# Layer 1's attention in nine steps of full row tiles, eight heads by sixteen frames

## The edit

- A step of the attention is now two tiles of 128 rows (the eight heads of a key head by 16 frames), with 256 keys for each. The 140 query frames are padded in front to 144: 18 tiles, nine steps. Where the 256 keys begin comes from a register, one of five offsets laid out per core by the host.
- The values of each of the five windows are copied into place by ScalarE.
- The halves of keys and queries are swapped by a product with a permutation matrix on TensorE. VectorE multiplies by cosine and sine and adds the key's; GpSimd adds the queries' and writes the copies for the low product.
- The keys of the core's own frames go to the score operand by ScalarE and VectorE, no longer through a DMA. Scores rotate through three PSUM banks, and the products with the values come one place earlier.

```diff
-NQ1 = N1 // 2
 KEYS1 = N0 + C_CACHE
-V1_BLOCKS = [(0, 66), (66, 128), (194, 128)]
-O_BLOCKS = [[(0, 66, 0), (66, 128, 1), (194, 64, 2)], [(66, 128, 1), (194, 128, 2), (N0, C_CACHE, None)]]
-O_KEYS = [(0, 258), (66, KEYS1)]
+O_F = 16
+O_PAD = -N1 % O_F
+NQ1 = N1 + O_PAD
+O_N = NQ1 // O_F
+O_W = 256
+O_TILES = [(g, f) for g in range(C_KV) for f in range(O_N)]
+O_STEPS = [O_TILES[2 * i:2 * i + 2] for i in range(O_N)]
+O_SHARE = (0, 0, 1, 1, 2, 3, 3, 4, 4)
+O_V = O_SHARE[-1] + 1
...
-        q2T = inside("q2T", [P, KT, N1])
-        kd = inside("kd", [P, C_KV, KEYS1])
-        v1 = inside("v1", [P, 3, P])
-        vc1 = inside("vc1", [P, P])
-        E2 = inside("E2", [NQ1, E2_N, 2, 384])
-        PT = inside("PT", [P, 2, 3, 2, NQ1])
+        q2T = inside("q2T", [P, KT, NQ1])
+        kd = inside("kd", [P, C_KV, C_CACHE])
+        v1 = inside("v1", [P, 4, 2, P])
+        v1f = inside("v1f", [P, O_V, 2, P])
+        E2 = inside("E2", [P, E2_N, 2, O_W])
+        PT = inside("PT", [P, 2, 4, P])
...
+        def by_frames(odd, t):
+            return q2T[HALVES[odd], t].rearrange("p (f c) -> p f c", c=O_F)
+        def by_group(tile, q):
+            g0, g1 = (g for g, _ in O_STEPS[q])
+            return tile[:, 0:2] if g0 != g1 else tile[:, g0:g0 + 1].to_broadcast([P, 2])
...
-                if i == NB - 1:
-                    sp.wait_ge(S("r_add"), RK1 + 1)
-                    for g in range(C_KV):
-                        for half in (0, 64):
-                            sp.dma_start(kd[half:half + 64, g, 0:N0], K1[64 * g:64 * g + 64, :]).then_inc(S("kd"), 16)
...
+            for c in range(4):
+                last = nc.gpsimd.tensor_copy(swap[:, 32 * c:32 * c + 32], ident[:, 32 * (c ^ 1):32 * (c ^ 1) + 32])
+            last.then_inc(S("swap"), 1)
...
+            pool.wait_ge(S("k1_rope"), 2)
+            pool.dma_start(out["k1"], K1[:, :]).then_inc(S("st"), 16)
             for t in range(KT):
-                rope(RQ1 + t)
-            pool.wait_ge(S("r_add"), RK1 + 1)
-            pool.dma_start(out["k1"], K1[:, :]).then_inc(S("st"), 16)
-            pool.wait_ge(S("v1_ev"), 2)
-            pool.dma_start(out["v1"], v1[:, 1:3, :]).then_inc(S("st"), 16)
-            for q, (t, i) in enumerate(O_STEPS):
-                n = O_KEYS[i][1] - O_KEYS[i][0]
+                pool.wait_ge(S("q_sin"), t + 1)
+                tt(q2T[:, t, O_PAD:NQ1], rt[:, t % 2, 0:N1], zs[:, t % 2, 0:N1], ALU.add).then_inc(S("q_rope"), 1)
+                pool.wait_ge(S("q_rope"), t + 1)
+                for odd in range(2):
+                    nc.gpsimd.tensor_copy(q2m[0:64, t // 4, :, odd, t % 4], by_frames(odd, t)).then_inc(S("q2_beside"), 1)
+                    pool.wait_ge(S("q2_beside"), 2 * t + odd + 1)
+            pool.wait_ge(S("v1_ev"), 1)
+            pool.dma_start(out["v1"], v1[:, 1:4:2, 0, :]).then_inc(S("st"), 16)
+            for q in range(O_N):
                 pool.wait_ge(S("o_rd"), q + 1)
-                e = E2[:, q % E2_N, :, 0:n]
-                nc.gpsimd.tensor_tensor(e, e, rd2[:, q % 2, :].unsqueeze(2).to_broadcast([NQ1, 2, n]), ALU.mult) \
-                    .then_inc(S("o_norm"), 1)
+                e = E2[:, q % E2_N]
+                tt(e, e, rd2[:, q % 2, :].unsqueeze(2).to_broadcast([P, 2, O_W]), ALU.mult).then_inc(S("o_norm"), 1)
...
+            def key_hi(g):
+                act.wait_ge(S("k1_rope"), 2)
+                for half in range(2):
+                    nc.scalar.copy(k1hi[HALVES[g ^ half], g, 0:N0], K1[HALVES[g], :]).then_inc(S("k1_hi"), 1)
             def query_hi(t):
-                act.wait_ge(S("r_add"), RQ1 + t + 1)
+                act.wait_ge(S("q_rope"), t + 1)
+                if t == 0:
+                    act.wait_ge(S("w_used"), UV1 + 1)
                 for odd in range(2):
-                    last = nc.scalar.copy(q2[HALVES[odd], t, odd], q2T[HALVES[odd], t])
...
+            def window_values(v):
+                if v == 0:
+                    act.wait_ge(S("v1_ev"), 3)
+                    act.wait_ge(S("kc1_in"), 32)
+                first = nc.s_assert_within(act.value_load(shift[0:1, 1 + O_V + v:2 + O_V + v]), 0, 3 * O_W,
+                                           skip_runtime_bounds_check_because="the host lays out 0 to 3 times O_W")
+                nc.scalar.copy(v1f[:, v].rearrange("p b c -> p (b c)"),
+                               v1.rearrange("p i b c -> p (i b c)")[:, bass.ds(first, O_W)]).then_inc(S("v1_f"), 1)
...
+            for q in range(O_N + 5):
+                if 4 <= q < O_N + 4 and q % 2 == 0:
                     i = q - 4
-                    if i % 2 == 0:
-                        act.wait_ge(S("o_tr"), i + 1)
-                        if i >= 2:
...
+                    for j in range(2):
+                        nc.scalar.activation(E2[:, q % E2_N, j, :], PS[:, q % 3, O_W * j:O_W * j + O_W], ACT.Exp,
+                                             bias=nm2[:, q % 2, j:j + 1], accum_out=sum2[:, q % 2, j:j + 1])
...
+                if q < O_V:
+                    window_values(q)
...
+            def query1_cos(t):
+                dve.wait_ge(S("w_used"), UQ1 + t + 1)
+                if t >= 2:
+                    dve.wait_ge(S("q_perm"), t - 1)
+                    dve.wait_ge(S("q_rope"), t - 1)
+                tt(usum[:, 0, t % 2, :], PS[:, 2 + t % 4, 0:N1], rB[:, bass.ds(own[0], N1)], ALU.mult).then_inc(S("q_sum"), 1)
+                dve.wait_ge(S("q_sum"), t + 1)
+                stt(rt[:, t % 2, 0:N1], usum[:, 0, t % 2, :], col(P_BIN + t), cosq1[:, :], ALU.add, ALU.mult)
+            def query1_sin(t):
+                dve.wait_ge(S("q_perm"), t + 1)
+                stt(zs[:, t % 2, 0:N1], PS[:, 2 + t % 4, QSW:QSW + N1], col(P_BSW + t), sinq1[:, :], ALU.add, ALU.mult) \
+                    .then_inc(S("q_sin"), 1)
+            def key1_lo(g):
+                dve.wait_ge(S("k1_hi"), 2 * g + 3)
+                tt(k1lo[0:64, g, 0:N0], K1[HALVES[g], :], k1hi[HALVES[g], g, 0:N0].bitcast(F32), ALU.subtract).then_inc(S("kd_lo"), 1)
             own.append(nc.s_assert_within(dve.value_load(shift[0:1, 0:1]), SHIFTS[0], SHIFTS[-1], skip_runtime_bounds_check_because="the host lays out one of SHIFTS"))
             norm_inverse(1)
-            for bank, dst in ((0, k1z), (1, v1T)):
-                dve.wait_ge(S("w_used"), UK1 + bank + 1)
-                tt(dst[:, :], PS[:, bank, 0:N0], rB[:, 0:N0], ALU.mult).then_inc(S("kv1_r"), 1)
-            rope(RK1)
-            for t in range(KT):
-                dve.wait_ge(S("w_used"), UQ1 + t + 1)
+            dve.wait_ge(S("w_used"), UK1 + 1)
+            tt(k1z[:, :], PS[:, 0, 0:N0], rB[:, 0:N0], ALU.mult).then_inc(S("kv1_r"), 1)
+            dve.wait_ge(S("tab1_in"), 64)
+            dve.wait_ge(S("kv1_r"), 1)
+            stt(rt[:, 0, 0:N0], k1z[:, :], col(P_BIN + 8), cosf[:, :], ALU.add, ALU.mult)
+            dve.wait_ge(S("k1_hi"), 2)
+            tt(k1lo[0:64, :, N0:KEYS1], kd[0:64], k1hi[0:64, :, N0:KEYS1].bitcast(F32), ALU.subtract).then_inc(S("kd_lo"), 1)
+            dve.wait_ge(S("k1_perm"), 1)
+            stt(zs[:, 0, 0:N0], PS[:, 6, 0:N0], col(P_BSW + 8), sinf[:, :], ALU.add, ALU.mult).then_inc(S("k1_rope"), 1)
+            dve.wait_ge(S("k1_rope"), 1)
+            tt(K1[:, :], rt[:, 0, 0:N0], zs[:, 0, 0:N0], ALU.add).then_inc(S("k1_rope"), 1)
+            dve.wait_ge(S("w_used"), UV1 + 1)
+            tt(v1T[:, :], PS[:, 1, 0:N0], rB[:, 0:N0], ALU.mult).then_inc(S("kv1_r"), 1)
+            dve.wait_ge(S("k1_rope"), 2)
+            query1_cos(0)
+            key1_lo(0)
+            for t in range(1, KT):
+                query1_cos(t)
+                query1_sin(t - 1)
+                if t == 2:
+                    key1_lo(1)
+                if t == 3:
+                    dve.wait_ge(S("v1_tr"), 1)
+                    v_ps = PS[:, 1, :].rearrange("p (b c) -> p b c", b=4)
+                    nc.vector.tensor_copy(v1[:, :, 0, :], v_ps).then_inc(S("v1_ev"), 1)
+                    nc.vector.tensor_copy(v1[:, 0:2, 1, :], v_ps[:, 2:4]).then_inc(S("v1_ev"), 1)
+                    nc.vector.tensor_copy(v1[0:64, 2, 1, :], v_ps[64:P, 3]).then_inc(S("v1_ev"), 1)
                 if t >= 2:
-                    dve.wait_ge(S("r_sw"), RQ1 + t - 1)
-                    dve.wait_ge(S("r_cos"), RQ1 + t - 1)
-                tt(usum[:, 0, t % 2, :], PS[:, 2 + t % 4, 0:N1], rB[:, bass.ds(own[0], N1)], ALU.mult).then_inc(S("q_sum"), 1)
-                if t >= 3:
-                    query1_lo(t - 3)
-                rope(RQ1 + t)
-                if t == 5:
-                    dve.wait_ge(S("v1_tr"), 1)
-                    nc.vector.tensor_copy(v1[:, 1:3, :], PS[:, 1, P:3 * P].rearrange("p (b c) -> p b c", b=2)).then_inc(S("v1_ev"), 1)
-                    nc.vector.tensor_copy(v1[0:V1_BLOCKS[0][1], 0, :], PS[0:V1_BLOCKS[0][1], 1, 0:P]).then_inc(S("v1_ev"), 1)
-            NO = len(O_STEPS)
-            for q in range(NO + 6):
-                if q < NO:
-                    t, i = O_STEPS[q]
```

(172 more changed lines are left out.)

126 lines of the change are left out of this document (39 added, 87 removed).

## The program it belongs to

```python
def rope(x, pos):
    ...
    x1, x2 = xf[..., :d // 2], xf[..., d // 2:]
    return jnp.concatenate([x1 * cos - x2 * sin, x2 * cos + x1 * sin], axis=-1).astype(x.dtype)

def sink_attend(q, k, v, sink, mask):
    s = jnp.einsum('...qkgd,...jkd->...kgqj', q, k).astype(jnp.float32) * (C_DH ** -0.5)
    if mask is not None:
        s = jnp.where(mask, s, -jnp.inf)
    sk = jnp.broadcast_to(sink.astype(jnp.float32)[:, :, None, None], s.shape[:-1] + (1,))
    p = jax.nn.softmax(jnp.concatenate([s, sk], axis=-1), axis=-1)[..., :-1]
    return jnp.einsum('...kgqj,...jkd->...qkgd', p.astype(v.dtype), v)

def odd_mixer(h, pos, k_cache, v_cache, w_in, b_in, w_out, sink):
    z = h @ w_in + b_in
    q, k, v = jnp.split(z, [C_HEADS * C_DH, C_HEADS * C_DH + C_KV * C_DH], axis=-1)
    q = rope(q.reshape(B, S, C_KV, C_GROUP, C_DH), pos)
    k = rope(k.reshape(B, S, C_KV, C_DH), pos)
    ...
    return o @ w_out, k_all[:, -C_CACHE:], v_all[:, -C_CACHE:]
```

## The kernel as it stood

| | before |
|---|---|
| time, median of 3 runs (lowest, highest) | 771.63 us (769.19, 771.74) |
| the profiled execution's own time | 772.43 us |
| its span, slowest core | 770.9 us |
| busy: PE, DVE, ACT, POOL | 90%, 62%, 47%, 18% |
| exponentials of 384 columns (ACT) x16, mean of one | 571 ns |
| scaling of 516 columns (POOL) x8, mean of one | 1049 ns |
| query projection product (PE), 140 columns, mean of one | 283 ns |

### Profiler output for the unedited kernel

How to read it: one execution, slowest core, us unless ns; L and a number is a source line. 1 busy time by engine, 2 the same in 40 slices (tenths; PEclk the granted TensorE clock), 3 DMA queues, 4 the chain that set the end, 5 groups by cost and what they waited for, 6 DMA issues and landing times.

```text
span 770.9 us, 14476 instructions; the slowest of 8 cores (763.7 to 770.9 us)
## 1 busy us (share of the span) xinstructions
PE 695.9 (90%) x4687; PEld 652.3 (85%) x4687; DVE 475.2 (62%) x968; ACT 365.1 (47%) x782; POOL 137.1 (18%) x159
## 2 busy tenths in 40 slices
PE   3899999757789999989999999999659899999995
PEld 3888879645678899989999999989647799999995
DVE  3781215777862768778888888894686315444444
ACT  5755118456663646343454444547865324222222
POOL 2367207488100010100000000000444300000000
PEclk9999999888889999999999999999957789999999
DMA  8932324131311545334454444439710058888800
GB/s 257 243 109 84 80 96 117 30 77 28 107 56 48 162 145 152 122 106 141 145 156 165 137 141 133 135 119 334 244 51 3 1 185 256 281 281 271 288 26 35
DMA packets 29210, 106.92 MB, mean 139 GB/s; under 512 B 3616, under 2 KB 4080, under 8 KB 28624
## 3 DMA queue, kind: packets, MB, share of 16 engines
q1 hardware_dynamic: 27296, 99.16, 41.1%
q0 software_dynamic: 1840, 6.84, 3.4%
HBM read 101.65 MB, written 2.49 MB: 135 GB/s over the span
## 4 chain that ended last, share of the span: by engine, by line
PE 61%; DVE 16%; issue 9%; ACT 6%; POOL 5%; DMA 1%; DVEq 0%; ACTq 0%; SPq 0%; POOLq 0%
PE PS L1374 24%; PE PS L1395 13%; PE PS L1452 6%; DVE wlo L940 5%; PE PS L1676 5%; DVE conv L943 4%; PE PS L1758 2%; PE PS L1568 2%; DMA wraw<-w 1%; POOL wsum L414 1%; ACT whi L601 1%; POOL pooled L414 1%; PE PS L1618 1%; DVE v1T L940 1%; PE PS L1493 1%
## 5 line engine op out<-in xcount | busy, mean ns | idle before, releaser
L940 DVE TENSOR_TENSOR wlo<-wraw,whi 128x1024 fp32r<-128x1024 f32 x90 | 111.4, 1249 | 41.4 <-ACT whi L601 41.4
L1374 PE MATMUL PS<-xhi,whi 128*128 128x322 f32 x368 | 116.2, 316 | 0.0
L1374 PE MATMUL PS<-xhi,wlo 128*128 128x322 f32 x368 | 114.5, 311 | 0.0
L1374 PE MATMUL PS<-xlo,whi 128*128 128x322 f32 x368 | 114.3, 311 | 0.0
L601 ACT CAST whi<-wraw 128x1024 fp32r<-128x1024 f32 x92 | 94.1, 1044 | 23.5 <-PEq L1457 10.7
L1395 PE MATMUL PS<-x,wbig 128*128 128x140 f32 x704 | 87.5, 283 | 0.0
L1395 PEld LDWEIGHTS PS<-x,wbig 128*128 128x128 f32 x704 | 85.4, 190 | 0.0
L1374 PEld LDWEIGHTS PS<-xlo,whi 128*128 128x128 f32 x368 | 69.8, 190 | 0.3
L1374 PEld LDWEIGHTS PS<-xhi,wlo 128*128 128x128 f32 x368 | 69.7, 189 | 0.0
L1374 PEld LDWEIGHTS PS<-xhi,whi 128*128 128x128 f32 x368 | 69.3, 188 | 0.3
L940 DVE TENSOR_TENSOR resid<-PS,resid 128x320 f32<-128x320 f32 (+3 forms) x112 | 48.2, 457 | 33.5 <-PE PS L1395 20.7
(11 more groups left out here) (231 smaller groups left out, 1509.5 us busy)
## 6 DMA issues: line engine op xcount, KB each, us to landing
wraw<-w SPq DMA_DIRECT2D x92, 512.0 KB, 4.0
wbig<-w SPq DMA_DIRECT2D x82, 512.0 KB, 5.5
xraw<-xt SPq DMA_DIRECT2D x3, 1024.0 KB, 14.9
whi<-whi SPq DMA_DIRECT2D x6, 256.0 KB, 3.5
resid<-xf POOLq DMA_DIRECT2D x1, 1288.0 KB, 10.6
xraw<-xt SPq DMA_DIRECT2D x2, 512.0 KB, 7.7
out_v<-values POOLq DMA_DIRECT2D x1, 768.0 KB, 8.0
invc<-invc POOLq DMA_DIRECT2D x1, 644.0 KB, 5.1
```

The costliest lines, as they stand in the source:

```text
L940: return nc.vector.tensor_tensor(dst, a, b, op)
L1374: last = nc.tensor.matmul(dst, w, x, start=start and i == 0, stop=stop and i == 2, skip_group_check=check)
```

## A guess before measuring

Layer 1's attention was taken as bound by TensorE's order with VectorE and ScalarE, not DMA. Gains of 23 us in the stage, about 4 ahead and nothing behind sum to 27: 771.6 - 27 = 745 us, range 735 to 757.

## On the chip

Change in run time: -2.9%.

The changed kernel takes 748.36 us (median; 747.23 to 750.36) against 771.16 us before (769.19 to 771.74). The ratio is 0.9713, 95% interval 0.97 to 0.9726: 22.8 us less. The profiled execution spans 746.3 us on its slowest core.

A forecast was written before the change was run, and what follows sets the result against it.

The forecast's parts named there:

- 2.7 us a step: Layer 1's attention: each of nine full-tile steps takes 2.7 us, 24 us together; the stage takes 34 us instead of 57.
- fill and drain: Layer 1's attention: filling and draining the pipeline, with table load and value-window copies, adds about 10 us to the nine steps.
- TensorE's own work: Layer 1's attention: TensorE needs an estimated 1.8 us a step at full clock and 3.0 at half.
- Ahead of the attention: Before the first score: products add about 2.5 us to TensorE, the idle stretch nearly closes; about 4 us net gain.
- The reason given for closing the gap: Before the first score: keys skip the DMA, the half swap leaves ScalarE, first scores need only four query units.
- Behind it: Output projection after the attention: runs partly at the low clock before and after, so no gain there.
- The strongest way to lose: Attention products addressed by a register stall TensorE, 0.78 us of issue each; 36 take 28 us and leave 773 us.
- The low clock: Layer 1's attention before the change: after at least five idle microseconds TensorE runs the steps at half clock, 1.2 GHz.

## Afterwards

### Why the prediction was right, and which of its steps missed

**The main cause.** The kernel went from 771.2 to 748.4 us because the attention's tiles now fill 128 rows where they had 70, and nine steps do the work of sixteen. A step costs its columns and its waits, not its rows: the maximum over 512 columns takes 688 ns on 128 rows, 682 on 64, and took 692 over 516 columns on 70. The stage fell from 57.8 to 38.8 us. With tiles of 64 rows and eighteen steps, all else of the change kept, it was 62.2 us and the kernel 773.7 us, so the whole gain was gone.

**The total.** Forecast were 745 us and a gain of 27; the medians show 748.4 and 22.8, inside the range of 735 to 757. It is a sum in which terms missed on both sides, and part of the agreement is luck: 3.3 us behind the attention that were put at nothing made up for most of what the attention gave less (19.0 us, not 23).

**Step that failed: 2.7 us a step.** The prediction took nine steps at 2.7 us and about 10 for fill and drain, 34 us in all; the stage took 38.8. In its middle, from the start of the sixth step's scores to that of the ninth's, a step took 4.1 us. TensorE's own work had been estimated rightly, at 3.0 us a step at half clock and 1.8 at full (a step without a wait took 3.1 and 1.8), but the order in VectorE's queue was left out: the eviction of an older step's transposes stood behind the newest step's work there, so TensorE waited for VectorE 1.5, 2.2 and 1.9 us at three steps. The first two of these waits, 3.7 us, are nearly all that the three middle steps took more than forecast (12.2 us, not 8.1). The change itself may have made them, for it put the products with the values one place earlier: before, with the same order on VectorE, TensorE waited 0.33 us at such a step. No run puts the products back alone, so this part is not shown. With the eviction alone moved ahead of the maximum the same steps took 2.5 us, the stage 31.1 and the kernel 739.4 us. On the slowest core, where the stage took 39.2 us, all outside the three steps took 27.0, against 25.9 in the forecast's sum (34 less 8.1).

**Ahead of the attention: 4 us net forecast, 2.1 measured.** The idle stretch fell from 7.5 to 1.9 us, as forecast. The query projection grew by 3.5 us, where about 2.5 had been put down for all the products added, the key's too. What was left out there is a wait: on the slowest core seven swap products took 1.9 us, and TensorE stood still for 1.4 us ahead of them, the longest time for VectorE's result. The reason given for closing the gap was partly wrong: with the queries swapped by ScalarE again (and their sine on GpSimd) the gap was 2.5 us all the same, the projection 15.6 us instead of 18.9, and the kernel 742.4 us. The swap by a product had no part in the gain; together with the sine on VectorE it cost some 6 us.

**Behind it: nothing forecast, 3.3 us measured.** The prediction let the output projection run partly at the low clock in both kernels. Before, TensorE was at half (1.2 GHz) from about 607 to about 621 us on the slowest core, into the projection; after, it had its full clock at 594 us when the projection began. The projection itself took 16.4 us instead of 19.2, which is 2.8 of the 3.3 us. With tiles of 64 rows the half clock at its start was back, and with it 2.9 us (155.2 us to the end, not 152.3).

**The strongest way to lose did not come.** Score products addressed by a register were priced at 0.78 us each. In the trace they follow one another in 0.12 us at full clock, as those before did, and the register operations ahead of them take 36 ns.

**The low clock.** That it rules most of the stage was seen rightly, but it is not what made the steps long by itself. With extra products that kept it at full throughout, the stage was 37.6 us, 1.2 less, with some of the extra products standing in the way. What it is worth alone stays open, between 1.2 and about 4.7 us (1.2 and the 3.5 us for which extra products stood on the chain of waits, an estimate).

### What to carry to other kernels

Where elementwise engines set a stage, count steps times columns, and fill the 128 rows: the time of an operation here was the same for 64, 70 and 128 rows. Before pricing a pipelined step by the sum of each engine's work, write down each engine's queue and look for an old step's operation that stands behind a new step's; one such order was worth 9 us here. Do it again when a step of the pipeline is moved to an earlier place, because an order that is harmless before may then stand on the path. A product with a permutation matrix that goes into a projection which keeps TensorE fully busy is paid on the path, with the wait for its operand: 3.5 us here with one added transpose.

### What the runs showed of the hardware that was not expected

The clock granted to TensorE moved with the order of the work on another engine: moving one VectorE operation brought it back to full by 574 to 578 us of the trace and kept it there, where the changed kernel fell to half once more (granted 0.60 in 582 to 586 us). And the next stage begins at the clock at which this one ends: its projection took 16.4 us in the changed kernel, which had the full clock there, and 19.2 us before and 19.3 with tiles of 64 rows, both of which began it at half. Holding the clock by fillers worked (1.00 in every window from 550 to 590 us) but brought only 1.2 us of stage time.
